# Giving out PSUM banks by longest out of use, in a one-core kernel of two layer stacks

## What was changed

A bank is now the first in an order of all eight that the taker's set allows, and whoever takes or claims a bank moves it to the end of that order. `claim`, which is also called directly for the output banks, now moves its bank too.

```diff
     def restart(self):
-        self.turn, self.done = 0, [[] for _ in range(8)]
+        self.order, self.done = list(range(8)), [[] for _ in range(8)]
 
     def take(self, key, among, until):
-        b = among[self.turn % len(among)]
-        self.turn += 1
+        b = next(n for n in self.order if n in among)
         self.of[key] = b
         return b, self.claim(b, until)
 
     def claim(self, b, until):
+        self.order.remove(b)
+        self.order.append(b)
         before, self.done[b] = self.done[b], until
         return before
```

## The computation

```python
for l in range(DEPTH):                     # DEPTH = 2
    h = swiglu(rms_norm(x, norm_pre[l, 0]), ffn1_gate[l], ffn1_up[l], ffn1_down[l])   # 1024 -> 2816 -> 1024
    x = x + 0.5 * rms_norm(h, norm_post[l, 0])
    h = parallel_head_groups(rms_norm(x, norm_pre[l, 1]), ...)     # retention and gated delta rule
    x = x + rms_norm(h, norm_post[l, 1])
    h = memory_cross_attention(rms_norm(x, norm_pre[l, 2]), rms_norm(mem, mem_norm[l]), ...)
    x = x + rms_norm(h, norm_post[l, 2])
    h = swiglu(rms_norm(x, norm_pre[l, 3]), ffn2_gate[l], ffn2_up[l], ffn2_down[l])
    x = x + 0.5 * rms_norm(h, norm_post[l, 3])
...
# then once: a second mixer (attention, HGRN2, RWKV, LRU) and a squared-ReLU MLP, 1024 -> 4096 -> 1024
```

## Baseline

| | |
|---|---|
| median of 3 runs | 1906.73 us (1903.44 to 1911.3) |
| the profiled execution | 1905.8 us, span 1904.0 us |
| PE, busy | 1824.6 us (96%) |
| DVE, busy | 1124.6 us (59%) |
| ACT, busy | 903.2 us (47%) |
| PE's share of the chain that ended last | 82% |

### Profiler output for the unedited kernel

One profiled execution on the slowest core, in us unless ns is written; L12 is line 12 of the kernel. 1 busy time (PEld: TensorE's weight loads), 2 busy tenths in 40 slices (PEclk: granted clock), 3 DMA queues, 4 the chain that ended last, 5 costly groups with the idle time before them and its releaser, 6 DMA issues.

```text
span 1904.0 us, 27225 instructions
## 1 busy us (share of the span) xinstructions
PE 1824.6 (96%) x11562; PEld 1596.3 (84%) x11562; DVE 1124.6 (59%) x1576; ACT 903.2 (47%) x1330; POOL 250.9 (13%) x207
## 2 busy tenths in 40 slices
PE   5999999999999999999989999998999999999998
PEld 5888899998688888888889999597888888758887
DVE  3676584544576666666675555456666252467665
ACT  4556565351455445545574444255545243225442
POOL 0000025531000000000012733000000021220000
PEclk9999999999999999999999999999999999799999
DMA  9564543323526654666352332436556341116651
GB/s 314 178 216 150 144 148 90 109 67 122 199 92 207 196 180 158 211 206 197 118 172 90 111 89 89 133 122 210 189 187 191 115 159 67 34 53 224 198 180 65
DMA packets 210818, 284.90 MB, mean 150 GB/s; under 512 B 7896, under 2 KB 186249, under 8 KB 210569
## 3 DMA queue, kind: packets, MB, share of 16 engines
q1 hardware_dynamic: 210697, 283.15, 46.4%
HBM read 282.09 MB, written 1.05 MB: 149 GB/s over the span
## 4 chain that ended last, share of the span: by engine, by line
PE 82%; DVE 9%; ACT 4%; issue 2%; POOL 1%; SPq 1%; DMA 1%; DVEq 0%; POOLq 0%; ACTq 0%
PE psum L976 19%; PE psum L489 11%; PE psum L491 10%; PE psum L490 10%; PE psum L978 8%; PE psum L1451 3%; PE psum L1381 3%; PE psum L1397 3%; DVE weights_lo L433 3%; PE psum L1486 2%; PE psum L1386 1%; DVE arena L2062 1%; PE psum L975 1%; ACT weights_hi L426 1%; PE psum L1465 1%
## 5 line engine op out<-in xcount | busy, mean ns | idle before, releaser
L976 PE MATMUL psum<-x_hi_lo,weights_hi 128*128 128x512 f32 x1504 | 532.1, 402 | 3.9 <-DVE arena L1119 3.4
L433 DVE TENSOR_TENSOR weights_lo<-weight_ring,weights_hi 128x2048 fp32r<-128x2048 f32 x192 | 434.2, 2289 | 144.8 <-ACT weights_hi L426 144.7
L426 ACT CAST weights_hi<-weight_ring 128x2048 fp32r<-128x2048 f32 x192 | 359.8, 1907 | 28.4 <-DVE xnT L2200 10.3
L978 PE MATMUL psum<-x_hi_lo,weights_lo 128*128 128x256 f32 x1316 | 372.0, 283 | 0.0
L976 PEld LDWEIGHTS psum<-x_hi_lo,weights_hi 128*128 128x128 f32 x1504 | 277.1, 190 | 58.0 <-DVE weights_lo L433 3.6
L978 PEld LDWEIGHTS psum<-x_hi_lo,weights_lo 128*128 128x128 f32 x1316 | 251.8, 191 | 7.6
L982 ACT COPY arena<-psum 128x256 f32<-128x256 f32 x188 | 69.4, 373 | 274.6 <-PE psum L976 274.1
L489 PE MATMUL psum<-weights_hi,h_hi_lo 128*128 128x512 f32 x480 | 187.9, 391 | 1.8 <-DVE h_hi_lo L3045 1.1
L491 PE MATMUL psum<-weights_hi,h_hi_lo 128*128 128x512 f32 x480 | 186.8, 389 | 0.0
L490 PE MATMUL psum<-weights_lo,h_hi_lo 128*128 128x512 f32 x480 | 186.8, 389 | 0.0
L490 PE MATMUL psum<-weights_lo,x_hi_lo 128*128 128x256 f32 (+1 forms) x544 | 161.2, 296 | 0.0
(11 more groups left out here) (485 smaller groups left out, 3447.7 us busy)
## 6 DMA issues: line engine op xcount, KB each, us to landing
weight_ring<-in_ffn_gate SPq DMA_DIRECT2D x44, 1024.0 KB, 5.5
weight_ring<-in_ffn_up SPq DMA_DIRECT2D x44, 1024.0 KB, 5.5
weight_ring<-in_ffn_down SPq DMA_DIRECT2D x44, 1024.0 KB, 5.0
weight_ring<-in_w_in SPq DMA_DIRECT2D x44, 1024.0 KB, 5.8
weight_ring<-in_mlp_w SPq DMA_DIRECT2D x32, 1024.0 KB, 5.4
weight_ring<-in_w_out SPq DMA_DIRECT2D x12, 1024.0 KB, 4.9
weight_ring<-in_xattn_k SPq DMA_DIRECT2D x8, 1024.0 KB, 5.6
weight_ring<-in_xattn_v SPq DMA_DIRECT2D x8, 1024.0 KB, 5.4
```

The source lines that it names most:

```text
L426: e.op.copy(hi_of(key), ring_t[:, slot_of(key), :]).then_inc(hi_cut.step(key), 1)
L433: e.op.tensor_tensor(w_lo[:, slot_of(key), :], ring_t[:, slot_of(key), :], hi_of(key).bitcast(F32), SUB).then_inc(lo_cut.step(key), 1)
L976: m = T.matmul(psum[:, b, :], part(0, k), flat(x_hl[:, k]), start=k == 0, stop=k == KD - 1)
L978: T.matmul(psum[:, b, 256:512], part(1, k), x_hl[:, k, 0, :], start=False, stop=False)
```

## Measured

Faster: a run takes 0.92% less time than it did.

The changed kernel takes 1890.55 us (1886.81 to 1892.99) against 1908.62 us for the kernel before on the same chip: ratio 0.9908, 95% interval 0.9890 to 0.9926, some 18 us less. The four runs of each do not overlap. The profiled execution, the shortest of the four, took 1886.81 us, its span is 1885.0 us against 1904.0. Lines of the kernel after stand two higher: the factor product L1020 is L1022, the gate product L976 and L978 are L978 and L980, VectorE's read of the row product L1119 is L1121.

A forecast was written before the change was run, and what follows sets the result against it. TensorE, busy 96% of the span, was the bound, so only its standstills and slow running after them could be won: 3 x (3.7 + 1.9) + 3.4 + 1.5, about 22 us, kept as 19, giving 1888 us, range 1880 to 1897.

The forecast's parts named there:

- The main cause: Feed-forward stage starts: transposes on banks 0 and 1 push the shared count, so the next taker waits on a row product's bank.
- a second part: Behind each factor product's wait: five gate pairs at 0.64 us cost 1.4 us, the slow factor product about 0.5 more.
- 3.4 + 1.5 us: First feed-forward stage: the gate product's 3.4 us wait, plus 1.5 us as the sum's last term.
- 5.6 us each: Three stages' factor products: 3.7 us standing still plus 1.9 us tail, written 3 x (3.7 + 1.9).
- the row product's own bank would be wanted only some 4 us later: Stage near 578 us: the factor gets a bank read long before; the row product's bank is wanted some 4 us later.
- some 22: Sum over three factor products and the first stage's gate product: 3 x (3.7 + 1.9) + 3.4 + 1.5, about 22 us.
- The allowance for the mixers: Mixers: rings of six and eight keep their distance; fixed banks in the second mixer shift phase, perhaps 3 us either way.
- The feared slowing of the recurrence: Second mixer: the recurrence might wait on inverse banks at each step, leaving its clock low, giving about 1920 us.

## Afterwards

### Why the prediction was right

The forecast was 1888 us and a fall of 19; measured were 1890.55 us and a fall of 18, in the range of 1880 to 1897.

**The main cause was named.** The kernel before hands out its PSUM banks by one turning count for all takers. At the start of a feed-forward stage two row products take two of banks 4 to 7. Two transposes that take banks 0 and 1 then step the same count, so the next taker of banks 4 to 7 got the bank of the first row product, one of the two newest. In three stages that taker is the factor product, a small matmul that spreads the norm's factor; in the first stage it is the gate product. TensorE then waited until VectorE, busy with weight cuts, had read the bank: 3.7 us at each factor product, 3.4 us at the first stage's gate product. It is shown from both sides: with only a separate count for banks 0 and 1 and all else as before, the kernel took 1888.15 us (ratio 0.9892); with the new order, but two banks skipped as the old count did, it took 1907.51 us (ratio 0.9992). The order that the change gives to the larger sets of the mixers brings nothing clear of the noise (the last ratio has an interval of 0.9982 to 1.0002).

**The wait has a second part, also forecast.** The prediction put about 1.9 us on each factor product's wait for matmuls at the lower clock behind it. Behind the factor product near 582 us the granted clock was 0.52, and is 1.00 in the kernel after. With the wait left in place but filled by 15 matmuls whose results nothing reads, the pairs of gate matmuls behind it came every 0.35 us in place of 0.64, and the four slow stretches cost 7.6 us less. The start times before and after divide the 20.8 us of the four places into 15.2 of standing still and 7.8 of slow running, less 2.2 for the new waits named below. The Trainium skill, TensorE: Matmul & The Clock Gate, section HAM oscillation — how this bites in real kernels, describes a kernel in which a wait, there for a transfer, lies between groups of matmuls and the next group starts cold. This case's trace shows the same behind a wait for a bank: 3.7 us of standing still, then 0.52.

**The terms were off in two places, and partly cancel.** The first stage was put at 3.4 + 1.5 us and brought 6.4: its slow stretch was longer, a granted clock of 0.54 from 36.0 to 42.8 us, worth 2.8. The three factor products were put at 5.6 us each and brought 4.8 each. The step that failed there is that the row product's own bank would be wanted only some 4 us later, taken to be after it had been read. The second half of the gate product wants it 3.4 us after the factor's start (575.7 against 572.29), while VectorE frees it 3.9 after (576.16), and TensorE waits 0.45 us; in start times each such wait costs 0.7 to 0.8. The reader's time had not changed, only TensorE's; a stall taken away left a remnant at the next user of the same bank. In all, the four places brought 20.8 us against some 22. That the end time came within 1 us of the forecast fall is in part luck: one term was 1.5 us too low, and three were 0.8 us too high each.

**The allowance for the mixers held.** The prediction left 3 us either way for the second mixer. It lost 1.8, nearly all in transposes near 1546 us that start 0.21 us apart in place of 0.11, at a granted clock of 0.50. Whether the shifted banks or the shifted times moved that stretch there wasn't tried; the kernel with the separate count for banks 0 and 1 has it too, while the kernel with the new order and the two banks skipped, which runs at the times of before, does not. The feared slowing of the recurrence there, to about 1920 us, did not come.

### What to carry to other kernels

A round-robin count over buffers is only as good as its weakest sharer: when takers of different sets step one count, a set can be handed one of its newest buffers while older ones lie free, as here. Look in the chain of waits for a producer held by the reader of a buffer that is not the oldest of its set, and price the wait with the slow matmuls behind it. The Trainium skill, Perfetto Trace Analysis, section Matmuls, advises that independent groups of matmuls rotate through different banks so that reading one overlaps the next. The trace here agrees, for in the kernel after the factor product and half of the gate product run while the row product's bank still waits for its read. It adds that the distance must hold: 11.2 us were lost at three factor products when a rotation of four banks skipped two.

### What the runs showed that was not expected

Stalls of nearly the same length were followed by slow stretches of different length: about 3.5 us behind the factor product near 582 us, which waited 3.7 us, and nearly 7 us behind the first stage's gate product, which waited 3.4. And slow stretches move: the kernel after has one near 1546 us that the kernel before doesn't have, and the kernel before with its waits filled by extra matmuls lost 6 us to one near 1680 us, in work that the kernel before did at 1.00 from 1685 to 1692. Executions of one kernel differ too: of 19 of the kernel before, 5 took 1903.1 to 1905.8 us at a mean granted clock of 0.986 to 0.988, and 14 took 1908.5 to 1911.1 at 0.982 to 0.985. The 4.4 us that the filled waits won by the medians are less than that spread, so the worth of the slow stretches rests on the matched start times. A gain of a few microseconds in such a kernel is safer read from the place in the trace than from the end time.
